# Router logits by token tile, without transposes back and without zero products

**Trace summary.** The page is one execution under the profiler, slowest core; times in us unless marked ns, Lnnn a source line. Parts: engine busy times, 40 slices in busy tenths (PEclk is TensorE's granted clock), DMA queues, the critical chain, the costliest instruction groups (busy, mean ns, idle before and its releaser), DMA issues.

```text
span 2772.7 us, 39586 instructions
## 1 busy us (share of the span) xinstructions
PE 2651.6 (96%) x12868; PEld 2146.9 (77%) x12868; DVE 2100.3 (76%) x2489; ACT 1607.7 (58%) x2100; POOL 21.5 (1%) x39
## 2 busy tenths in 40 slices
PE   7899999989999999999999988999999999999997
PEld 5678778777887787878997866788887887888875
DVE  6766677677666656766457765899989899999998
ACT  3556444456554444344444453677877777777776
POOL 0000000000000000000000000000000000000000
PEclk8999999999999999999999997999999999999998
DMA  8655567665544755545555402999999999999995
GB/s 303 227 202 172 169 219 261 210 212 190 191 167 141 240 182 198 181 137 173 180 182 167 155 1 94 323 365 330 363 330 363 335 346 348 333 361 334 364 352 208
DMA packets 190534, 665.98 MB, mean 240 GB/s; under 512 B 22880, under 2 KB 30688, under 8 KB 189776
## 3 DMA queue, kind: packets, MB, share of 16 engines
q1 hardware_dynamic: 186512, 647.66, 67.0%
q0 software_dynamic: 3904, 16.76, 1.9%
HBM read 663.29 MB, written 1.05 MB: 240 GB/s over the span
## 4 chain that ended last, share of the span: by engine, by line
PE 85%; DVE 7%; ACT 3%; DVEq 2%; DMA 2%; issue 1%; SPq 0%; ACTq 0%
PE ps L467 47%; PE ps L473 23%; PE ps L487 3%; DVE wlo L1976 2%; PE ps L566 2%; PE ps L492 1%; PE ps L1266 1%; DMA ada_raw<-in_w_ada 1%; ACT whi L1386 1%; PE ps L665 1%; DVE mod_sum L2000 1%; DMA proj<-in_w_ada 1%; PE ps L777 1%; PE ps L600 0%; ACT att L1605 0%
## 5 line engine op out<-in xcount | busy, mean ns | idle before, releaser
L1976 DVE TENSOR_TENSOR wlo<-raw,whi 128x1024 fp32r<-128x1024 f32 x698 | 849.7, 1224 | 397.3 <-ACT whi L1386 386.1
L1386 ACT ACTIVATE whi<-raw 128x1024 fp32r<-128x1024 f32 x698 | 735.4, 1060 | 604.3 <-PE ps L473 533.6
L467 PE MATMUL ps<-whi,xh 128*128 128x512 f32 (+3 forms) x1248 | 449.3, 370 | 3.8 <-ACT proj L1426 3.4
L467 PE MATMUL ps<-whi,xl 128*128 128x512 f32 (+3 forms) x1248 | 437.5, 361 | 0.0
L467 PE MATMUL ps<-whi,gathered_hi 128*128 128x512 f32 x896 | 360.5, 402 | 2.6 <-DVE att L2250 1.8
L467 PE MATMUL ps<-whi,gathered_lo 128*128 128x512 f32 x896 | 354.3, 395 | 0.0
L473 PE MATMUL ps<-wlo,xh 128*128 128x512 f32 (+3 forms) x1248 | 292.7, 362 | 0.0
L473 PE MATMUL ps<-wlo,gathered_hi 128*128 128x512 f32 x896 | 281.9, 395 | 0.0
L467 PEld LDWEIGHTS ps<-whi,xh 128*128 128x128 f32 x1248 | 236.1, 189 | 43.8 <-ACT proj L1426 4.2
L467 PEld LDWEIGHTS ps<-whi,xl 128*128 128x128 f32 x1248 | 236.3, 189 | 35.4 <-issue 1.7
L467 PE MATMUL ps<-whi,yh 128*128 128x512 f32 (+2 forms) x592 | 237.5, 404 | 9.3 <-issue 2.7
(11 more groups left out here) (424 smaller groups left out, 3571.5 us busy)
## 6 DMA issues: line engine op xcount, KB each, us to landing
raw<-in_moe_w_in SPq DMA_DIRECT2D x227, 512.0 KB, 5.0
spare<-in_moe_w_in SPq DMA_DIRECT2D x165, 512.0 KB, 5.3
mod_b<-in_moe_w_out SPq DMA_DIRECT2D x165, 512.0 KB, 5.3
raw<-in_w_ff SPq DMA_DIRECT2D x128, 512.0 KB, 4.3
raw<-in_w_in SPq DMA_DIRECT2D x96, 512.0 KB, 4.4
work<-in_moe_w_in SPq DMA_DIRECT2D x56, 512.0 KB, 5.2
work<-in_moe_w_out SPq DMA_DIRECT2D x56, 512.0 KB, 4.9
ada_raw<-in_w_ada SPq DMA_DIRECT2D x48, 512.0 KB, 4.6
```

What stands on the lines that cost most here:

```text
L467: e.matmul(ps[0:lhs[2], banks[t], at:at + width], part[:, k0 + j, t * P:t * P + lhs[2]], whi[:, slot, w], start=first and j == 0 and part ...
L1386: e.activation(whi[:, slot, :], src, ACT.Copy).then_inc(split_hi, 1)
L1976: e.tensor_tensor(wlo[:, slot, :], src, whi[:, slot, :].bitcast(F32), ALU.subtract).then_inc(split_lo, 1)
```

**Starting point.**

| what | before |
|---|---|
| median of 3 runs | 2771.09 us (2768.58 to 2773.77) |
| profiled execution: time, span | 2774.84 us, 2772.7 us |
| busy share of the span: PE, DVE, ACT | 96%, 76%, 58% |
| share of the chain that ended last: PE, DVE, ACT | 85%, 7%, 3% |
| VectorE begins to compare the logits | 1714.96 us |
| the first one-hot matrix is written | 1723.55 to 1724.15 us |
| TensorE begins the first gather | 1725.19 us |
| the first product of the first expert | 1734.18 us |

**Task.**

```python
def moe_swiglu(x, w_router, w_in, w_out):
    xf = x.reshape(B * S, D)                       # 256 x 1024
    logits = (xf @ w_router).astype(jnp.float32)   # 256 x 8
    top_v, top_i = lax.top_k(logits, TOP_K)        # 2 of 8
    w = jax.nn.softmax(top_v, axis=-1)
    gate = jnp.sum(jax.nn.one_hot(top_i, N_EXPERTS) * w[..., None], axis=1)
    for e in range(N_EXPERTS):
        out = out + gate[:, e:e + 1] * swiglu(xf, w_in[e], w_out[e])
```

**Change tried.** The logits of each token tile are made by 24 products with the tile's columns as weights and the router's 8 columns moving, which gives tokens by experts at once. Tile 0's products stand between the turns of tile 0 and those of tile 1. The transposes back, the copy of the experts-by-tokens logits and the 26 zero products go; the scaling of x by ALPHA moves behind the copy of the places. As one job is gone, jobs from there on fall to the other engine's side.

```diff
-                tile_turns(src, 0)(e)
-                idle(IDLE[0])
+                tile_turns(src, 0)(e)
+                def router_products(t):
+                    def fill(e, bank):
+                        n = 0
+                        for b in range(KB):
+                            for part, r in ((xh, router_h), (xh, router_l), (xl, router_h)):
+                                mm = e.matmul(ps[:, bank, 0:N_EXP], part[:, b, t * P:(t + 1) * P], r[:, b, :],
+                                              start=n == 0, stop=n == 3 * KB - 1)
+                                n += 1
+                        return mm
+                    return fill
+                turned(e)
+                job(e, router_products(0))
+                clear(e)
                 tile_turns(src, 1)(e)
                 turned(e)
-                clear(e)
-
-                def fill(e, bank):
-                    n = 0
-                    for b in range(KB):
-                        for part, r in ((xh, router_h), (xh, router_l), (xl, router_h)):
-                            mm = e.matmul(ps[0:N_EXP, bank, 0:S], r[:, b, :], part[:, b, :],
-                                          start=n == 0, stop=n == 3 * KB - 1)
-                            n += 1
-                    return mm
-                job(e, fill)
-                clear(e)
-                for t in range(NT):
-                    job(e, lambda e, bank: e.transpose(ps[:, bank, 0:N_EXP], logitT[:, t * P:(t + 1) * P],
-                                                       ident[0:N_EXP, 0:N_EXP]))
-                idle(IDLE[1])
+                job(e, router_products(1))
                 source(e)
...
-                idle(IDLE[2])
                 source(e)
...
             def experts(e):                                   # ScalarE
+                logits = [plain(logit[:, t, :], lambda bank: ps[:, bank, 0:N_EXP]) for t in range(NT)]
+                jobs(e, logits[0:1])
                 turn_second(e)
                 e.activation(xth, x[:, :, :], ACT.Copy).then_inc(act_ready, 1)
                 e.activation(st[:, 30:31], k_("eps"), ACT.Exp)
-                jobs(e, [plain(logitT, lambda bank: ps[0:N_EXP, bank, 0:S])]
-                     + [plain(logit[:, t, :], lambda bank: ps[:, bank, 0:N_EXP]) for t in range(NT)])
+                jobs(e, logits[1:2])
...
                 e.tensor_tensor(xtl, x[:, :, :], xth.bitcast(F32), ALU.subtract)       # VectorE
-                e.drain()
-                e.tensor_scalar(x[:, :, :], x[:, :, :], ALPHA, None, ALU.mult)
-                jobs(e, [plain(logitT, lambda bank: ps[0:N_EXP, bank, 0:S])]
-                     + [plain(logit[:, t, :], lambda bank: ps[:, bank, 0:N_EXP]) for t in range(NT)])
+                jobs(e, [plain(logit[:, t, :], lambda bank: ps[:, bank, 0:N_EXP]) for t in range(NT)])
                 act_copied(e)
...
                 jobs(e, [plain(place[:, t, :], lambda bank: ps[:, bank, 0:16]) for t in range(NT)])
+                e.tensor_scalar(x[:, :, :], x[:, :, :], ALPHA, None, ALU.mult)
                 act_copied(e)
```

More of the change, by code:

```diff
@@ L62 @@
 CAP = 128
-IDLE = (14, 4, 8)
 ATT_UNITS, FF_UNITS = 88, 64
@@ L424, in program @@
         logit = route[:, 0:16].rearrange("p (t e) -> p t e", t=NT)
-        logitT = att[0:N_EXP, 5120:5120 + S]
         sel = route[:, 16:32].rearrange("p (t e) -> p t e", t=NT)
@@ L1220, in src @@
                     return x[:, t, b * P:(b + 1) * P]
-                def idle(n):
-                    for _ in range(n):
-                        e.matmul(ps[:, 5, :], zero[0:1, 0:P], zero[0:1, :], start=True, stop=True)
                 tile_turns(src, 0)(e)
-                idle(IDLE[0])
+                def router_products(t):
[11 more added lines that the diff above has]
+                clear(e)
                 tile_turns(src, 1)(e)
                 turned(e)
-                clear(e)
-                def fill(e, bank):
-                    n = 0
-                    for b in range(KB):
-                        for part, r in ((xh, router_h), (xh, router_l), (xl, router_h)):
-                            mm = e.matmul(ps[0:N_EXP, bank, 0:S], r[:, b, :], part[:, b, :],
-                                          start=n == 0, stop=n == 3 * KB - 1)
-                            n += 1
-                    return mm
-                job(e, fill)
-                clear(e)
-                for t in range(NT):
-                    job(e, lambda e, bank: e.transpose(ps[:, bank, 0:N_EXP], logitT[:, t * P:(t + 1) * P],
-                                                       ident[0:N_EXP, 0:N_EXP]))
-                idle(IDLE[1])
+                job(e, router_products(1))
                 source(e)
```

**Predicted.** One unoverlapped chain across TensorE, ScalarE and VectorE between layer norm and first expert was taken to pass changes to the end one for one: 2.6 plus 0.2 us, less some for full clock, gave 2773.3 us, range 2767 to 2778.5.

**Outcome.** The edit cost 0.67% of the run time.

| | before | after |
|---|---|---|
| median | 2770.79 us (4 runs, 2768.58 to 2773.77) | 2789.04 us (4 runs, 2787.34 to 2790.04) |
| ratio, 95% interval | | 1.0067, 1.0054 to 1.0079 |
| profiled execution: time, span | 2774.84 us, 2772.7 us | 2790.04 us, 2788.0 us |

A forecast was written before the change was run, and what follows sets the result against it.

The forecast's parts named there:

- slow case: Expert stage: the jobs' swapped engines also cost 0.5 us in each of eight experts, 2778 us; slower by over 0.2%: 0.16.
- the prediction's own sum: Whole kernel: logits 2.6 us later plus 0.2 behind them, together plus 2.8, less some for products at full clock.
- the router's order: Layer norm to logits: tile 0's 24 products take 5.2 us at half clock, tile 1's turns start 2.9 later, logits 2.6.
- what stands behind the logits: Logits to first gather: about 1 us gained without zero products, 1.23 us scaling of x now ahead; plus 0.2.
- the weight stream: Loading of expert weights: starts some 4 us later, with eight microseconds of slack.

**Why the prediction was wrong.**

The prediction was 2773.3 us, range 2767 to 2778.5; the kernel takes 2789.0.

**The main cause.** A job is a product that TensorE makes into one of two banks in turn; ScalarE copies out the one bank and VectorE the other. The router made five jobs and now makes four, so all later jobs swap engines. Seven of the eight gathers of expert tokens run beside an expert's products. In each, TensorE then waits 1.2 us for VectorE's copy of the last one-hot matrix and 0.8 us for its copy of the last gathered remainder (the lo part of the tokens), 14.2 us in all by the list of waits; the gathers start 129.5 us apart instead of 127.3. With nothing but the jobs' old engines put back in the changed kernel the time fell from 2789.04 to 2775.25 us; with nothing but the engines swapped in the kernel before it rose from 2770.15 to 2784.13.

**The step that failed.** The prediction saw the swap and put it into its slow case as "0.5 us in each of eight experts", and left it out of the sum. The size was wrong: it measured 2.0 us of waiting in each of seven gathers. The 0.5 rested on no row. With 14.2 us for it, the prediction's own sum (2771.09 and 2.8 for the router) comes to 2788.1, against 2789.0 measured. A copy lasts nearly as long on either engine (0.6 us on ScalarE, 0.7 on VectorE), which makes the swap look small; what counted was what stands ahead of the copy in its engine's order. Each block of expert weights is split in two steps: ScalarE rounds it and VectorE then subtracts. The timeline of before had the order to be seen in it: ScalarE copied the remainder 0.97 us after it began its step (1775.73 to 1776.70 us), and VectorE's step began only at 1776.82, behind ScalarE's. In the kernel after, the copy stands behind VectorE's step and comes 2.23 us after ScalarE's began. With VectorE's two copies moved one split sooner, and the engines left swapped, the time was 2771.31 us against 2769.78 for the kernel before beside it (ratio 0.9995 to 1.0014): the same copies cost nothing that shows in another place of the order.

**Right: the router's order.** The prediction put each token tile's 24 products, of 128x128 weights and 8 columns, at 5.2 us at the half clock; the clock was 0.50 and they took 5.29 and 5.30. It put the start of tile 1's turns (the transposes that make columns out of its rows) 2.9 us later and the comparing of the logits 2.6 us later; they came 2.9 and 2.7 later, counted from tile 0's turns. Tile 1's products can't begin before its turns, which stand behind tile 0's products; the gap that these fill was 2.7 us long and they need twice that.

**Nearly right: what stands behind the logits.** It expected 0.2 us more from the logits to the first gather (1 us less of zero products, 1.2 more of the scaling of x, moved there); the trace shows 0.8 more (11.00 against 10.23). Taking out the zero products alone gave 0.6 us in the trace of the kernel before, not 1: the gather still began 0.5 us behind the one-hot matrices, and not at once as the prediction had it. The time was 2769.07 us against 2770.15, which is no difference (ratio 0.9988 to 1.0007).

**Right: the weight stream.** The prediction let the loading of expert weights start some 4 us later without cost. It started 4.0 us later (27.6 us after the first turn, against 23.6), and no wait for expert weights appeared in the list of waits of the changed kernel.

**What is left.** With the jobs' old engines put back the changed kernel is still 5 us above the one before. In its one trace the stretch up to the first expert is 3.4 us longer, as after the change. Another 3.0 lie in the first expert, where that execution ran some 6 us longer at the half clock, worth about 3 us (an estimate: 6 us at half speed do 3 us of work); behind it the gathers are as far apart as before. The kernel after has the same 3.0 us there (38.9 us from the first product to the second gather, against 35.9), on top of the swap. That the change causes this clock was not shown: with VectorE's copies moved instead, on the same router, the first expert's clock rose as early as before, counted from its first product, and from there to the second gather it took 35.9 us, as before. Why the clock rose later in two of the three traces with the new router stays open.

**What to carry to other kernels.**

Where work alternates between two engines by a running count, taking out one item hands every later item to the other engine, however far away. Before such a change is judged, list what follows by its new owner and ask, for each item that another engine waits for, what stands ahead of it in that owner's order and for whom that waits. Nearly equal durations do not settle it: here the same copies cost 14 us or none that shows, by one place in the order.

**What the hardware showed beyond that.**

The zero products did not hold up the clock. It was granted 0.50 from 1703 us on while the first 14 of them were still running (to 1704.06), and taking out all 26 changed neither that nor the time (2769.07 against 2770.15 us). In the router of the kernel before it rose once, at the end of the 24 wide products (256 columns moving), and it did so without the zero products too. With the new products, which move 8 columns, it stayed at 0.50 from 1697 to 1733 us. The rows are of the kernel before, of it without zero products, and of the kernel after:
```profile
1713.00:1716.00 3.00, 2.09 (x13) 0.91 (x11) 1.92 (x8) 0.55 (x2) 0.00 (x0) 0.97 0.02 5
```
```profile
1707.00:1710.00 3.00, 1.40 (x10) 0.79 (x8) 1.90 (x7) 0.55 (x2) 0.00 (x0) 0.93 0.00 0
```
```profile
1697.00:1733.00 36.00, 25.71 (x109) 23.45 (x110) 19.02 (x46) 8.97 (x14) 1.06 (x2) 0.50 0.38 142
```

The first expert's clock differed between the traces, and no run here shows what set it. In the changed kernel with the jobs' old engines put back, it was low, high and low again, after a short idle of TensorE from 1744.4 to 1746.2:
```profile
1731.00:1736.00 5.00, 5.00 (x14) 3.84 (x13) 2.30 (x2) 1.25 (x2) 0.00 (x0) 0.50 1.03 419
1737.00:1744.00 7.00, 7.00 (x31) 5.62 (x30) 6.02 (x5) 5.21 (x5) 0.00 (x0) 1.00 0.84 305
1747.00:1749.00 2.00, 2.00 (x6) 1.52 (x6) 1.29 (x2) 0.00 (x0) 0.00 (x0) 0.50 0.94 365
```
In the kernel before, the same idle (1747.0 to 1748.8) was followed by 1.00. The Trainium skill, "TensorE: Matmul & The Clock Gate", section "What's actually happening", names the two levels, 1.2 and 2.4 GHz, and says that activity releases the lower one. Both levels are in these rows, and they show that the same code of the first expert can meet either.
